# Eight-core hybrid encoder trunk: mixer phases placed by hand in each MLP slot, residual sums moved to VectorE, a group's own values kept in SBUF

**Profiler page.** One profiled execution on the slowest core, in us unless ns is written; L12 is line 12 of the kernel. 1 busy time (PEld: TensorE's weight loads), 2 busy tenths in 40 slices (PEclk: granted clock), 3 DMA queues, 4 the chain that ended last, 5 costly groups with the idle time before them and its releaser, 6 DMA issues.

```text
span 4169.5 us, 60487 instructions; the slowest of 8 cores (4151.0 to 4169.5 us)
## 1 busy us (share of the span) xinstructions
PE 3300.7 (79%) x17968; PEld 1553.3 (37%) x17968; DVE 1900.4 (46%) x4406; ACT 1413.0 (34%) x2399; POOL 471.0 (11%) x400
## 2 busy tenths in 40 slices
PE   3696979798897989796775976867869787786877
PEld 1243434343343434343332433423434343343433
DVE  2443444444444444442443543544456554545641
ACT  1322232323223232323432523424335253433521
POOL 1111111120201111120011010020010200101021
PEclk8898989999999999998997988988979999998998
DMA  9498676777757576677747647656645353544433
GB/s 199 109 208 214 170 194 175 198 187 188 207 155 193 157 204 174 182 183 153 183 129 153 195 110 175 184 133 160 169 149 168 116 185 117 178 137 157 164 107 109
DMA packets 252040, 690.74 MB, mean 166 GB/s; under 512 B 78608, under 2 KB 112656, under 8 KB 249616
## 3 DMA queue, kind: packets, MB, share of 16 engines
q1 hardware_dynamic: 240816, 594.06, 47.1%
q0 software_dynamic: 10912, 92.81, 14.9%
HBM read 699.81 MB, written 140.59 MB: 202 GB/s over the span
## 4 chain that ended last, share of the span: by engine, by line
PE 56%; DMA 17%; DVE 8%; issue 7%; ACT 4%; POOL 4%; SPq 1%; DVEq 1%; ACTq 0%; POOLq 0%
PE PS L675 31%; PE PS L702 18%; DMA h_kept<-h 5%; DMA v_kept<-U 3%; PE PS L790 3%; DMA h<-h_kept 2%; POOL h L644 2%; PE PS L805 2%; POOL h L645 2%; PE PS L710 2%; ACT junk L816 2%; DVE stat L926 2%; ACT hs L844 2%; DMA xslot<-w_half 1%; DMA xslot<-w 1%
## 5 line engine op out<-in xcount | busy, mean ns | idle before, releaser
L675 PE MATMUL PS<-hnM,mslot 128*128 128x512 bf16 x4608 | 1086.8, 388 | 27.7 <-DVE pnt L1057 21.0
L702 PE MATMUL PS<-mslot,hidT 128*128 128x512 bf16 x4608 | 1084.8, 389 | 8.7 <-DMA mslot<-w 6.6
L675 PEld LDWEIGHTS PS<-hnM,mslot 128*128 128x128 bf16 x4608 | 452.8, 100 | 572.8 <-issue 90.5
L702 PEld LDWEIGHTS PS<-mslot,hidT 128*128 128x128 bf16 x4608 | 452.0, 100 | 526.3 <-issue 54.3
L1092 DVE TENSOR_TENSOR U<-PS,U 128x512 f32<-128x512 f32 (+3 forms) x1024 | 452.2, 484 | 347.9 <-PE PS L790 242.2
L911 ACT ACTIVATE U<-U 128x512 bf16<-128x512 f32 x640 | 399.6, 630 | 453.2 <-DVE U L1092 416.5
L867 ACT ACTIVATE rtmp<-PS 128x512 bf16<-128x512 f32 x576 | 340.4, 594 | 563.9 <-PE PS L675 400.4
L675 PE MATMUL PS<-xslot,actT 128*128 128x512 bf16 x1472 | 384.3, 422 | 170.2 <-DVE pnt L1017 94.8
L1023 DVE TENSOR_TENSOR hidT<-rtmp 128x512 bf16<-128x512 bf16 x576 | 300.2, 530 | 340.7 <-ACT rtmp L867 328.7
L710 PE MATMUL PS<-identb,hs 128*128 128x128 bf16 x1184 | 108.3, 248 | 430.6 <-ACT hs L844 429.7
L816 ACT ACTIVATE junk<-PS 128x512 bf16<-128x512 f32 (+1 forms) x216 | 158.9, 736 | 664.0 <-PE PS L675 379.4
(11 more groups left out here) (66 smaller groups left out, 2296.7 us busy)
## 6 DMA issues: line engine op xcount, KB each, us to landing
mslot<-w_half SPq DMA_DIRECT2D x544, 512.0 KB, 5.6
xslot<-w_half SPq DMA_DIRECT2D x212, 512.0 KB, 6.6
w_half<-w POOLq DMA_DIRECT2D x132, 512.0 KB, 7.8
U<-rb SPq DMA_DIRECT2D x64, 640.0 KB, 6.0
h_kept<-h SPq DMA_DIRECT2D x56, 512.0 KB, 6.4
h<-h_kept SPq DMA_DIRECT2D x56, 512.0 KB, 7.8
U<-v_kept SPq DMA_DIRECT2D x128, 130.0 KB, 5.7
mslot<-w POOLq DMA_DIRECT2D x32, 512.0 KB, 11.2
```

Of the source, the lines that this page charges most:

```text
L675: i = pe.matmul(out, lhsT=lhs(kc), rhs=rhs(kc), start=(kc == 0), stop=(kc == 7))
L702: i = pe.matmul(bank(b), lhsT=hidT[:, j, tcol(t)], rhs=w[:, jj % 4, :], start=(j == 0), stop=(j == 31))
```

**Timings so far.**

| | before |
|---|---|
| time, median of 3 runs | 4153.08 us (4151.43 to 4471.72) |
| profiled execution, its own time | 4171.7 us |
| its span on the slowest core (core 3) | 4169.5 us |
| granted TensorE clock, dies 0 and 1 | 0.914, 0.913 |
| TensorE busy | 79% of the span |
| VectorE, ScalarE, GpSimd busy | 46%, 34%, 11% |
| one gMLP slot, for example 1344 to 1528 us | 184 us |
| one slot of the first attention layer, 2535 to 2827 us | 292 us |
| one slot of the last layer, 3335 to 3575 us | 240 us |

**Reference program.**

```python
def gmlp_spatial_gating(h, w_in, ln_g, ln_b, w_s, b_s, w_out):
    uv = jax.nn.gelu(h @ w_in)
    u, v = jnp.split(uv, 2, axis=-1)
    v = layer_norm(v, ln_g, ln_b)
    v = v.reshape(bsz, nblk, GMLP_BLOCK, GMLP_GROUPS, GMLP_GROUP_DIM)
    ...
    sv = jnp.einsum('gij,bnjgd->bnigd', w_masked, v)
    sv = sv + jnp.transpose(b_s)[None, None, :, :, None]
    gate = sv.reshape(bsz, seq, GMLP_WIDTH)
    return (u * gate) @ w_out

def chunk_band_attention(h, w_q, rel_table, w_o, k_band, v_band, valid):
    q = (h @ w_q).reshape(bsz, nc, CHUNK, ATTN_HEADS, HEAD_DIM)
    s = jnp.einsum('bcqhd,bckhd->bchqk', q, k_band).astype(jnp.float32)
    s = s * (HEAD_DIM ** -0.5) + relative_bias(rel_table).astype(jnp.float32)[None, None]
    s = jnp.where(valid[None, :, None, None, :], s, NEG_INF)
    p = jax.nn.softmax(s, axis=-1).astype(h.dtype)
    o = jnp.einsum('bchqk,bckhd->bcqhd', p, v_band).reshape(bsz, seq, D_MODEL)
    return o @ w_o

def reference(x, norm_g, ...):
    h = x
    for layer in range(DEPTH):            # 4 layers: 2 gMLP, 2 attention
        g = norm_g[layer]
        if layer < N_A_LAYERS:
            m = gmlp_spatial_gating(rms_norm(h, g[0]), ...)
        else:
            if layer == N_A_LAYERS:
                k_band, v_band, valid = shared_kv_band(h, kv_norm_g, w_k, w_v)
            m = chunk_band_attention(rms_norm(h, g[0]), ..., k_band, v_band, valid)
        h = h + rms_norm(m, g[1])
        f = jnp.square(jax.nn.relu(rms_norm(h, g[2]) @ w_up[layer])) @ w_down[layer]
        h = h + rms_norm(f, g[3])
    return h
```

**Change tried.**

- Placement: the mixer of the next item starts at plan time 13.5 instead of 10. Its first norm is laid out over 7.8 units with offsets of its own, its middle part is spread up to 46 (gMLP) or 44.5 (attention), and the four output projections follow 3.2 units apart with their norm chains at fixed offsets. The halo's phase stands at 12.5 to 24.5, with its attention up to 45.5. In the closing, the stores come 3.0 instead of 2.0 units behind their sum, and the loads 6.5 instead of 4.2.
- Residual sums: VectorE adds them; GpSimd no longer does. The post-norm is split in two: the product of PSUM and the norm's weight needs no inverse root and goes ahead of it, and one scalar_tensor_tensor then scales by the inverse root and adds to the stream. The MLP's first half is multiplied by its weight on the copy out of PSUM.
- The inverse root is found tile by tile, with two instructions in each Newton step instead of three. The ring of ReLU outputs has three buffers instead of two.
- Values: all values of the item's own group stay in SBUF (`vown`) for the attention of that item. They are stored in two DMAs instead of eight, with longer rows. Before, they were stored and read back; after, only the previous group's values are loaded for each pair of heads, and in the last layer the own group's values are loaded once per item. The attention no longer waits for the store of the own group's values.
- The first loads of weights are issued a little later in the opening phase.

```diff
-NHS, NPT, NSTMP, NREL = 3, 4, 2, 2
+NHS, NPT, NSTMP, NREL = 3, 4, 2, 3
...
 def closing_steps(k):
     out = [(0.1, ("frs", k))]
     for t in range(4):
-        at = 0.3 + 1.0 * t
-        out += [(at, ("fin", k, t)), (at + 0.3, ("fadd", k, t)), (at + 2.0, ("sth", k, t))]
+        at = 0.6 + 1.4 * t
+        out += [(at, ("fin", k, t)), (at + 3.0, ("sth", k, t))]
         if k + 2 < len(ITEMS):
-            out.append((at + 4.2, ("ldh", HALO if k == 8 else k + 2, t)))
+            out.append((at + 6.5, ("ldh", HALO if k == 8 else k + 2, t)))
     return out
 
 
-def norm_in(k):
-    out = [(("sq", "x", k, 0), 0.3), (("sq", "x", k, 1), 0.5), (("rs", "x", k, 0), 0.3), (("sq", "x", k, 2), 0.3),
-           (("sq", "x", k, 3), 0.3), (("hs", "x", k, 0), 0.4), (("rs", "x", k, 1), 0.2), (("hs", "x", k, 1), 0.2),
-           (("tr", "x", k, 0), 0.3), (("ev", "x", k, 0), 0.2), (("hs", "x", k, 2), 0.3), (("tr", "x", k, 1), 0.3),
-           (("ev", "x", k, 1), 0.2), (("hs", "x", k, 3), 0.3), (("tr", "x", k, 2), 0.3), (("ev", "x", k, 2), 0.2),
-           (("tr", "x", k, 3), 0.3), (("ev", "x", k, 3), 0.9)]
+def norm_in(k, at):
+
+    steps = [(0.0, "sq", 0), (0.3, "rs", 0), (1.0, "sq", 1), (1.3, "rs", 1), (1.6, "hs", 0), (2.4, "sq", 2), (2.7, "rs", 2),
+             (2.9, "hs", 1), (3.2, "tr", 0), (3.3, "ev", 0), (3.8, "sq", 3), (4.1, "rs", 3), (4.3, "hs", 2), (4.6, "tr", 1),
+             (4.7, "ev", 1), (5.5, "hs", 3), (5.8, "tr", 2), (5.9, "ev", 2), (7.0, "tr", 3), (7.1, "ev", 3)]
+    return [(at + d, (kind, "x", k, t)) for d, kind, t in steps]
+
+
+def norm_out(k, at, apart):
+
+    out = []
+    for t in range(4):
+        a = at + apart * t
+        out += [(a, ("out", k, t)), (a + 0.1, ("psq", k, t)), (a + 0.7, ("pmul", k, t)), (a + 1.0, ("prs", k, t)),
+                (a + 1.3, ("padd", k, t)), (a + 1.8, ("sq", "n", k, t)), (a + 2.4, ("rs", "n", k, t)), (a + 3.5, ("hs", "n", k, t)),
+                (a + 4.5, ("tr", "n", k, t)), (a + 4.6, ("ev", "n", k, t))]
     return out
 
 
-def norm_out(k, outs):
-
-    def chain(t):
...
+def gmlp_steps(k, start, last):
+    l, g = where(k)
+    out = [(start, ("ws", k))] if g == 0 else []
+    out += norm_in(k, start)
     x = []
-    x += outs(0) + [(("out", k, 0), 0.4)]
...
-    def gate(t):
-        return [(("gate", k, t), 0.3), (("gmul", k, t), 1.0)]
-
-    return x + norm_out(k, gate)
+    for t in range(4):
+        x += [(("gate", k, t), 0.2), (("gmul", k, t), 0.3)]
+    return out + spread(x, start + 7.8, last) + norm_out(k, last + 0.3, 3.2)
 
 
 def value_steps(k):
@@ -140,29 +138,31 @@
     for s in range(2):
         for t in range(4):
             x.append((("vv", k, s, t), 0.4))
-            if s or t:
-                x.append((("stv", k, (4 * s + t - 1) // 4, (t - 1) % 4), 0.0))
-    return x + [(("stv", k, 1, 3), 0.0)]
-
-
...
+def attention_steps(k, start, last):
     l, g = where(k)
-    x = norm_in(k)
+    at = start if k > 10 else 24.7
+    out = [(at, ("ldp", k, 0)), (at, ("ldp", k, 1))] + norm_in(k, start)
+    if l == 3:
+        out = [(start - 1.0, ("ldv", k))] + out
     if g == 1:
-        x = [(("gains", k), 0.0)] + x
-    if l == 2:
-        x += value_steps(k)
...
-    x += [(("turn", k, t), 0.3) for t in range(4)]
-    x.append((("rest", k), 1.5))
-    return x + norm_out(k, lambda t: [])
-
-
-def mixer_steps(k):
-    x = gmlp_steps(k) if where(k)[0] < 2 else attention_steps(k)
-    return halo_steps() + x if k == 10 else x
-
-
-def spread(steps, first, end):
-    whole = sum(gap for _, gap in steps)
-    out, at = [], 0.0
-    for step, gap in steps:
-        out.append((first + (end - first) * at / whole, step))
-        at += gap
-    return out
+    out += spread(x, start + 7.8, last)
+    out += [(last + 0.1, ("turn", k, t)) for t in range(4)]
+    return out + norm_out(k, last + 2.5, 3.2)
+
+
+def mixer_steps(k, start):
+    if where(k)[0] < 2:
+        return gmlp_steps(k, start, 46.0)
+    if k == 10:
+        return halo_steps(start - 1.0, 24.5) + attention_steps(k, 21.5, 45.5)
+    return attention_steps(k, start, 44.5)
...
-            steps += spread(mixer_steps(k + 1), 10.0 if k else 2.0, 63.5)
+            steps += mixer_steps(k + 1, 13.5 if k else 2.0)
...
     uT = U[:, 0:4096].rearrange("p (c t) -> p c t", c=8)
     vF = U[:, 4096:12288].bitcast(F32).rearrange("p (t d) -> p t d", t=4)
-    vn = U[:, 12288:16384].rearrange("p (t d) -> p t d", t=4)
-    lnt = U[:, 16384:20480].bitcast(F32).rearrange("p (a d) -> p a d", a=2)
-    wsT = U[:, 20480:21504].rearrange("p (g i) -> p g i", g=8)
-    bsz = U[:, 21504:22528]
+    vn = U[:, 4096:12288].rearrange("p (t d) -> p t d", t=4)[:, :, 0:1024]
+    lnt = U[:, 12288:16384].bitcast(F32).rearrange("p (a d) -> p a d", a=2)
+    wsT = U[:, 16384:17408].rearrange("p (g i) -> p g i", g=8)
+    bsz = U[:, 17408:18432]
+    ones = U[:, 18432:18560]
 
     KTp = [U[:, i * 1024:(i + 1) * 1024] for i in range(2)]
-    VAp = [U[:, 2048 + i * 1040:3088 + i * 1040].rearrange("p (w d) -> p w d", w=8) for i in range(2)]
-    vst = [U[:, 4128 + i * 520:4648 + i * 520].rearrange("p (h d) -> p h d", h=8) for i in range(4)]
-    Rbp = [U[:, 6208 + i * 2560:8768 + i * 2560].bitcast(F32).rearrange("p (h x) -> p h x", h=2) for i in range(2)]
-    qT = [[U[:, 11328 + (2 * i + j) * 512:11840 + (2 * i + j) * 512] for j in range(2)] for i in range(2)]
-    PT = [U[:, 13376 + i * 512:13888 + i * 512] for i in range(NPT)]
-    stmp = [U[:, 15424 + i * 1024:16448 + i * 1024].bitcast(F32) for i in range(NSTMP)]
-    ob = U[:, 17472:21568].rearrange("p (t d) -> p t d", t=4)
+    VPp = [U[:, 2048 + i * 520:2568 + i * 520].rearrange("p (w d) -> p w d", w=4) for i in range(2)]
+    vown = U[:, 3088:7248].rearrange("p (a t d) -> p a t d", a=8, t=4)
+    Rbp = [U[:, 7248 + i * 2560:9808 + i * 2560].bitcast(F32).rearrange("p (h x) -> p h x", h=2) for i in range(2)]
+    qT = [[U[:, 12368 + (2 * i + j) * 512:12880 + (2 * i + j) * 512] for j in range(2)] for i in range(2)]
+    PT = [U[:, 14416 + i * 512:14928 + i * 512] for i in range(NPT)]
+    stmp = [U[:, 16464 + i * 1024:17488 + i * 1024].bitcast(F32) for i in range(NSTMP)]
+    ob = U[:, 18512:22608].rearrange("p (t d) -> p t d", t=4)
...
                 if kind == "stv":
-                    _, k, s, t = step
+                    _, k, s = step
                     g = where(k)[1]
-                    sp.wait_ge(*a_vv.at(k, s, t))
-                    sp.dma_start(out=v_d[g, 4 * s:4 * s + 4, :, t, :].rearrange("a p c -> p a c"),
-                                 in_=vst[t].rearrange("p (a two) d -> p a (two d)", a=4)).then_inc(v_out[t], 16)
-                    v_stores[t] += 1
+                    sp.wait_ge(*a_vv.at(k, s, 3))
+                    if k == 10:
+                        sp.wait_ge(*d_set.at("ones"))
+                    sp.dma_start(out=v_d[g, :, 4 * s:4 * s + 4, :], in_=vown[:, 4 * s:4 * s + 4, :, :].rearrange("p a t d -> p a (t d)")
+                                 ).then_inc(v_out[s], 16)
+                if kind == "ldv":
+                    k = step[1]
+                    sp.wait_ge(*p_V.at(k - 1, 79))
+                    sp.dma_start(out=vown.rearrange("p a t d -> p a (t d)"), in_=v_d[where(k)[1]]).then_inc(m_vown, 16)
...
-                    sp.wait_ge(k_out[b], 16 * k_stores[b])
-                    if l == 2 and p in (0, 4):
-                        for t in range(4):
-                            sp.wait_ge(v_out[t], 16 * v_stores[t])
+                    sp.wait_ge(k_out[b], 16 * (4 * (k - 9) if l == 2 else 20))
+                    for half in range(2):
+                        if p == 0:
+                            sp.wait_ge(v_out[half], 16 * (k - 9 if l == 2 else 5))
                     sp.dma_start(out=KTp[b][:, 0:512], in_=k_d[g - 1, p]).then_inc(m_kt[b], 16)
                     if l == 3:
                         sp.dma_start(out=KTp[b][:, 512:1024], in_=k_d[g, p]).then_inc(m_kt[b], 16)
                     sp.dma_start(out=Rbp[b].rearrange("p h x -> p (h x)"), in_=rb_d[l - 2, p]).then_inc(m_rb[b], 16)
-                    sp.dma_start(out=VAp[b][:, 0:4, :], in_=v_d[g - 1, p]).then_inc(m_va[b], 16)
-                    sp.dma_start(out=VAp[b][:, 4:8, :], in_=v_d[g, p]).then_inc(m_va[b], 16)
+                    sp.dma_start(out=VPp[b].rearrange("p w d -> p (w d)"), in_=v_d[g - 1, :, p, :]).then_inc(m_va[b], 16)
...
-                if kind == "padd":
-                    _, k, t = step
-                    pool.wait_ge(*d_pn.at(k, t))
-                    pool.tensor_tensor(out=H[hbuf(k)][:, t, :], in0=H[hbuf(k)][:, t, :], in1=pnt[:, :], op=ALU.add).then_inc(*g_padd.tick(k, t))
-                if kind == "fadd":
-                    _, k, t = step
-                    h = H[hbuf(k)]
-                    pool.wait_ge(*d_fin.at(k, t))
-                    pool.tensor_tensor(out=h[:, t, 0:512], in0=h[:, t, 0:512], in1=fraw[:, t, :], op=ALU.add)
```

(154 more changed lines are left out.)

65 lines of the change are left out of this document (21 added, 44 removed).

**Outcome.** The kernel now needs 9.3% less time.

The changed kernel takes 0.907 of the time before (95% interval 0.903 to 0.911): 3,763 and 3,768 us against 4,151 and 4,153 us. Timed again on another chip, beside 4,178 to 4,187 us for the kernel before, it took 3,777 and 3,782 us, a ratio of 0.903 (0.901 to 0.906). Disturbed runs, several per cent longer, occurred with every kernel here and lie in the plain medians; ratios and comparisons leave them out.

The account below looks back on a forecast made before the run. TensorE was taken to set the order, with its idle time to be won. Savings of 120, 90, 35, 40, 8 and 10 us sum to 303 us, so 3850 us, range 3750 to 3960 us.

Parts of the forecast that it names:

- The round trip of the residual stream in the gMLP slots: gMLP slots: later mixer start and VectorE's sooner closing shorten the wait for first transposes, 15 us in each of eight, 120 us.
- The first attention layer: Three slots: split post-norm, wider spacing and values in SBUF take most of the waits, net 30 us each, 90 us.
- The halo's slot: The slot with two mixers: should give 35 us.
- The last layer: Four slots with last-layer mixers: 10 us each, 40 us.
- What the squeezed attention gives back: First attention layer: 80 score steps in about 23 MLP units hide bias and exponential less well, 10 us lost per slot.
- The rival case: VectorE's chain paces attention, losing 35 us in eight slots; gMLP slots win nothing; near 4260 us; slower given 0.02.
- The clock: TensorE: a shorter idle time should let the clock stay up, priced at 10 us.
- Opening and end: Opening and end of the kernel: 8 us together.

**Why the prediction was right: less idle time, and a clock that stays up.**

The forecast of 3,850 us, range 3,750 to 3,960, held, with the direction and the size. Its sum of savings was 303 us; the span of the profiled execution fell by 403 us, from 4,169.5 to 3,766.7 us, and the times of 3,763 and 3,768 us lie close to the fast end of the range. The main cause is TensorE's idle time, which fell by 324 us, from 812 to 488 us between its first and its last matmul, and through it the clock, which made the same 17,968 matmuls 88 us shorter (3,301 to 3,212 us busy); the time ahead of the first matmul and behind the last grew by 9 us. In part the forecast was lucky: it counted 285 us of idle time for sixteen slots and 293 us went there, but the eight gMLP slots gave 73 instead of 120 us of that and the four of the last layer 73 instead of 40, and these misses nearly cancel. No one part of the change carries this. With the old placement and all else new the kernel took 0.938 of the time before; with the placement new, but GpSimd's sums and the values' way through DRAM as before, 0.948; with the whole change 0.907 and, on another chip, 0.903.

- **The round trip of the residual stream in the gMLP slots** (a store and a load of each tile before the next mixer may begin) was to give 15 us in each of eight. It gave 9.7 us, 77 us in all (1,507 to 1,430); 50 us of that are waits for the scaled stream (172 to 122 us over the eight slots), 23 us other waits, 14 of them for the MLP's banks at the closing, and 4 us shorter matmuls. Both reasons given were too strong. The first was that a start 3.5 units later and a first transpose 3.2 units behind it put 12 us more MLP matmuls in front of that transpose (a unit of plan time is eight such matmuls). But the old plan has the first transpose at 13.7 and not at 10, so the new 16.7 is 3 units later and not 6.7: TensorE came to them 25.2 us after the slot's start before and 28.4 us after it in the changed kernel. These are the first transposes of the slots that begin at 1479.4 us before and at 1238.9 us after (start us, us, what, and in brackets the idle time ahead):

```profile
1520.74 1.01 PE L710 MATMUL PS<-identb,hs 128*128 128x128 bf16 x8 [16.11 <-ACT hs L844]
```

```profile
1279.22 1.01 PE L698 MATMUL PS<-identb,hs 128*128 128x128 bf16 x8 [11.93 <-ACT hs L837]
```

The second reason was that VectorE would close the stream sooner than GpSimd. With only the old placement put back it did, the first store leaving 4.6 us after the slot's start in most slots for 7.2 us before; in the changed kernel, whose closing is placed later, it leaves at 6.5 us, and the fourth at 16 to 26 us for 16 to 20 before. The transfers took longer too: the median store went from 6.4 to 12.4 us and the median load from 7.8 to 10.1 us.

What helped beside this is an order in the new first norm that the forecast did not name. Before, the first scaling stood on ScalarE behind the squares of all four tiles, so the chain ran through the fourth tile's store and load (15.92 and 6.45 us in one slot); after, it stands behind two, and the chain runs through the first tile's (11.75 and 16.29 us, or 10.51 and 17.64 us). Taken together, the first scaling began 43.8 us after the slot's start before and 42.1 us after the change, on average over the eight slots. What this order is worth alone was not tried. Undoing the placement alone took the whole gain of these slots away (1,517 us), but the placement without the new sums and values gave only 41 of the 77 us (1,465 us), and with the sums alone back on GpSimd the slots took 1,470 us, 21 us of it waits for the MLP's banks. Placing the loads behind all four stores made the kernel 0.8 points slower.
- **The first attention layer** was to give 30 us in each slot. Its idle time fell by 34 us in each (217 to 116 us over three) and the slots by 46 us. The values kept in SBUF are the largest part that one change undone took back: with them through DRAM again the halo's slot and these three took 1,129 us instead of 1,030 to 1,036; with only the placement old they took 1,067 us, and with only the sums on GpSimd 1,043.
- **The halo's slot** was put at 35 us and gave 55 us (344.5 to 289.7), 46 us of it idle time.
- **The last layer** was put at 10 us in each slot and gave 27 us (957 to 847 over four). This step was too small. The wait for the scaled stream fell from 22.8 to 3.2 us in a slot: 10.5 us of the 22.8 stood at the slot's first transposes (0.3 us after), which TensorE reaches 28.4 instead of 21.7 us into the slot, and 12.3 us at those behind the output projections (2.9 us after). The wait for the post-norm product fell from 8.8 us to none. Spacing and shorter chain stand in for each other: the new placement without the new sums and values brought the four slots to 859 us, the new sums and values with the old placement to 884, both together to 842 to 847.
- **What the squeezed attention gives back**: 10 us in each slot was the estimate. TensorE's waits ahead of the weighted sums rose from 13 to 26 us, so 13 us in each, and the old placement brought them back to 13. The rival case, an attention paced by its chain of bias and exponential that loses 35 us in each slot, did not come.
- **The clock** was priced at 10 us. This was the term furthest off: it gave 88 us, which are contained in the gains of the slots above. The trace shows two levels of it, 1.2 and 2.4 GHz. Before, TensorE ran or waited at the lower one for 683 us, after, for 249 us. The rows show what does it. At a slot's end of the last layer before (start us, us, what, and in brackets the idle time ahead and who ended it):

```profile
3777.82 1.01 PE L710 MATMUL PS<-identb,hs 128*128 128x128 bf16 x8 [6.75 <-ACT hs L844]
3778.63 5.14 PE L702 MATMUL PS<-mslot,hidT 128*128 128x512 bf16 x16
```

and in the same place after:

```profile
3619.75 0.61 PE L698 MATMUL PS<-identb,hs 128*128 128x128 bf16 x8 [0.83 <-ACT hs L837]
3620.19 3.62 PE L690 MATMUL PS<-mslot,hidT 128*128 128x512 bf16 x16
```

After 6.75 us of idle time eight transposes took 1.01 us and sixteen matmuls 5.14 us; after 0.83 us the same work took 0.61 and 3.62 us. The granted clock was 0.70 from 3778.6 to 3783.8 us before and 1.00 from 3620.2 to 3623.8 us after. A single wait of 7 us thus costs nearly 2 us more behind it. The Trainium skill, "TensorE: Matmul & The Clock Gate", section "What's actually happening", describes two states of the array's clock, 1.2 GHz after idle time and 2.4 GHz under activity; the trace agrees, with these durations. In a slot of the last layer the granted clock rose from 0.91 to 0.99 and the busy time fell from 188.0 to 177.7 us, more than a third of the 28.8 us that the slot lost.

- **Opening and end** were put at 8 us together. The first closing came 11 us earlier and the last one's tail took 13.5 instead of 25.8 us, so with 2 us in the last slot it was 25 us.
- **The move to VectorE did not load it more.** The sum of a post-norm tile took 2.34 us on GpSimd and the scaling and sum together 1.28 us on VectorE. The separate scaling of the MLP's first half had taken 1.48 us on average: 0.75 us in each of the 18 that no addition on GpSimd overlapped, 1.72 us on average in the 54 that one did. The addition with the scaling in it takes 0.74 us. The product behind the ReLU, unchanged, took 0.53 us on average before, 0.54 us with the sums alone back on GpSimd and 0.42 us after. The Trainium skill, "GPSIMD Engine Reference", section "3.1 Elementwise — side-by-side cycle accounting", gives a plain addition of 2,048 float32 columns as taking 1.96 times as long on GpSimd as on VectorE; here 512 columns took 1.40 to 1.67 us there and 0.69 us on VectorE, a factor of 2.0 to 2.4, so the trace agrees with its lower end.

What stays open: how the share of the placement (3.1 to 3.5% of the time before if it is taken away last, 0.938 less 0.907 or 0.903, and 5.2% if it comes alone, 1 less 0.948) divides between the later start, the order inside the first norm, the spacing of the output projections and the order of the closing was not tried. Nor was what the shorter inverse root and the third ReLU buffer give by themselves, which the 5.2% hold as well.

**What to carry to other kernels.**

Price an idle gap of TensorE with the slow matmuls behind it: here 324 us less idle time brought 88 us more. Where several steps shorten or hide the same chain, undo each one alone and keep each one alone before giving out the gain, since the parts do not add up (5.2% for one part alone, 6.2% without it, 9.7% together). Count how much later a step stands from where it stood, and not from where its phase began: here 12 us of cover were counted where 3 us were added. Packing a phase tighter moves its latency into sight; here it cost 13 us a slot and paid, since what it made room for was worth more.

**What the runs showed of the hardware.**

The mean rate did not tell how long a 512 KB store took: over the run the rate rose from 166 to 182 GB/s, but the median store of the stream went from 6.4 to 12.4 us, and with the sums alone back on GpSimd it was 8.8 us at 178 GB/s. That the moments at which the stores are issued make the difference is likely, but no run changed them alone.

Additions on GpSimd slow some of VectorE's instructions and not others. In the kernel before, `scalar_tensor_tensor` on 512 float32 columns with both inputs in SBUF took 0.75 us when no addition on GpSimd overlapped it (18 times) and 1.72 us on average, up to 3.3 us, when one did (54 times); the bf16 product of 512 columns behind the ReLU took 0.42 us (479 times) and 1.07 us (97 times). The `scalar_tensor_tensor` of the same shape with one input in PSUM (L1057) took 0.75 us without an overlap (19 times) and 0.74 us with one (53 times).
